# First stage of a hybrid decoder step: order of loads, of the dt copy and of the S5 states

### Which function is being tuned?

```python
xn = rmsnorm(h, p['norm_mix_g'])
proj = (xn @ p['w_in']).astype(f32)                       # D = 2048
z, xbc, dt_raw, u5, gate_b, gate_c, hv, upool = split_cols(proj, IN_SPLIT_SIZES)
xbc_full = jnp.concatenate([conv_prev.astype(f32), xbc], axis=1)
xbc_c = jax.nn.silu(causal_dwconv(xbc_full, p['ssd_conv_w'].astype(f32)) + p['ssd_conv_b'].astype(f32))
dt = jax.nn.softplus(dt_raw + p['ssd_dt_bias'].astype(f32))
...
abar = jnp.exp(lam * delta)                               # S5, complex
bbar = ((abar - 1.0) / lam)[..., None] * lax.complex(p['s5_b_re'].astype(f32), p['s5_b_im'].astype(f32))
bu = jnp.einsum('gnk,btgk->btgn', bbar, ug)
a_pow, hs = lax.associative_scan(_lin_combine, (jnp.broadcast_to(abar, bu.shape), bu), axis=1)
...
new_st = (xbc_full[:, -(SSD_CONV - 1):], ssd_new, s5_re, s5_im, sc_full[:, -(SC_CONV - 1):], pool_new)
# after it: cross-attention over 256 memory rows, an MLP of width 8192, a final norm
```

### What does the change do?

It changes these things:

- GpSimd's tables for the S5 output, the pool and the gate wait for the spread row scales; ScalarE loads the constants only after the third piece of the activations, and the first two groups of activation rows after the last piece.
- ScalarE copies dt from PSUM ahead of all squares.
- The transposed powers stand at steps 2 to 9 of the second u5 pair (before: 6 to 13), the transposes of u5 are done by pairs, and S5 states 0 and 1 at steps 13 and 15 of that pair; states 2 and 3 in the first x pair. Each state has two PSUM banks of its own. The first x pair waits for VectorE's state 1.
- On VectorE the table `rt` comes after dt and ahead of the states; the states become a function.
- The conv states are held as 3 rows of 6 values for each partition, so that the two stores have pieces of 72 bytes instead of 12; a small GpSimd copy gathers them.

```diff
@@ -308,7 +308,8 @@
-        sc4 = new("sc4", [P, NX, 4])
+        sc4 = new("sc4", [P, 4, NX])
+        xl3 = new("xl3", [P, 3, NX])
...
@@ -480,7 +481,8 @@
-        V_BANK = (2, 3)
+        V_BANK = ((4, 5), (6, 7), (2, 3), (0, 1))
+        U5P_BANK = (6, 7, 0, 1)
@@ -543,9 +545,10 @@
-            load(sc4[:, :, 0:3], io["state_conv"], s.st_in)
+            load(sc4[:, 0:3, :], io["state_conv"], s.st_in)
             step(pool.memset(bz[:], 0.0), s.zero)
             step(pool.memset(bct[:].rearrange("p a b -> p (a b)"), 0.0), s.zero)
+            pool.wait_ge(s.rsb_done, 1)
             for i in range(2):
                 load(cp_[i][:], io["s5_c"][i], s.row_in)
             load(poolw[:], io["pool_w"], s.row_in)
@@ -566,9 +569,10 @@
-                step(pool.tensor_copy(sc4[:, f, 3], xs[:, f, NM - 1]))
+                step(pool.tensor_copy(sc4[:, 3, f], xs[:, f, NM - 1]))
+                step(pool.tensor_copy(xl3[:, :, f].rearrange("p a b -> p b a"), xs[:, f, NM - 4:NM - 1]))
                 for i in range(4):
-                    tt(y if i == 0 else t, sc4[:, f, i], cvw[:, f, i], ALU.mult)
+                    tt(y if i == 0 else t, sc4[:, i, f], cvw[:, f, i], ALU.mult)
@@ -578,12 +582,12 @@
-            pool.wait_ge(s.dt_ask, 1)
+            pool.wait_ge(s.v_ev, 1)
             load(po[OB:OB + HIST, O_POOL:O_POOL + GW], io["state_pool"], s.pst_in)
             pool.wait_ge(s.x_ev, 8)
             own_conv(0, 4)
-            load(outs["xbc_p"], xs[:, :, NM - 4:NM - 1], s.po_out)
-            load(outs["xbc_s"], sc4[:, :, 1:4], s.po_out)
+            load(outs["xbc_p"], xl3[:], s.po_out)
+            load(outs["xbc_s"], sc4[:, 1:4, :], s.po_out)
@@ -643,7 +647,6 @@
             load(lam[:], io["s5_lam"], s.cst_in)
-            load(cst[:], io["consts"], s.cst_in)
@@ -660,16 +663,20 @@
-            act.wait_ge(s.cst_in, 32)
-            go(s5c[:, 0, :], lam[:, 2, :], ACT.Exp, s.s5_act)
             act.wait_ge(s.gain_in, 16)
             for i, (k0, k1) in enumerate(PIECES):
                 act.wait_ge(xt_in[i], 16)
                 for k in range(k0, k1, 2):
                     go(xt[:, k, :], xt[:, k, :], ACT.Copy, s.xa_rdy, scale=gains[:, 0, k:k + 1])
                 if i == 2:
-                    rows_in(0)
-                    rows_in(1)
+                    load(cst[:], io["consts"], s.cst_in)
+            rows_in(0)
+            rows_in(1)
+            act.wait_ge(s.cst_in, 32)
+            go(s5c[:, 0, :], lam[:, 2, :], ACT.Exp, s.s5_act)
+            act.wait_ge(s.dt_done, 1)
+            go(dtc[:, 0:HM], ps[:, 3, 0:HM], ACT.Copy, s.dtc_ev)
+            go(dtc[:, HM:NM], ps[:, 2, P:P + HM], ACT.Copy, s.dtc_ev)
             act.wait_ge(s.xv_rdy, 1)
             squares(0)
             squares(1)
@@ -683,9 +690,6 @@
             squares(4)
             act.wait_ge(s.rs_ask, 1)
             step(act.activation(rs[:, 0:NT + 1], rs[:, 0:NT + 1], ACT.Sqrt), s.rs_rdy)
-            act.wait_ge(s.dt_done, 1)
-            go(dtc[:, 0:HM], ps[:, 3, 0:HM], ACT.Copy, s.dtc_ev)
-            go(dtc[:, HM:NM], ps[:, 2, P:P + HM], ACT.Copy, s.dtc_ev)
             squares(5)
             squares(6)
             load(hh[:], io["hh"], s.hh_in)
@@ -699,11 +703,13 @@
-            act.wait_ge(s.u5_ev, 8)
-            go(u5t[:], u5c[:, :, O_OWN:NM], ACT.Copy, s.u5t_ev)
-            for t in range(NT):
-                act.wait_ge(s.u5p_done, t + 1)
-                go(u5p[:, t, :], ps[0:W, t % 2, :], ACT.Copy, s.u5p_ev)
+            for i in range(4):
+                if i == 2:
+                    act.wait_ge(s.u5_ev, 8)
+                    go(u5t[:], u5c[:, :, O_OWN:NM], ACT.Copy, s.u5t_ev)
+                act.wait_ge(s.u5p_done, i + 1)
+                go(u5p[:, 2 * (i % 2):2 * (i % 2) + 2, 256 * (i // 2):256 * (i // 2) + 256],
+                   ps[0:W, U5P_BANK[i], :].rearrange("p (a b) -> p a b", a=2), ACT.Copy, s.u5p_ev)
@@ -896,25 +902,23 @@
-            def turn_u5(t):
-
-                pe.wait_ge(s.u5_ev, 8)
-                if t >= 2:
-                    pe.wait_ge(s.u5p_ev, t - 1)
-                for f in range(4):
-                    i = pe.transpose(ps[0:W, t % 2, P * f:P * f + P], u5c[:, f, W * t:W * t + W], idn)
-                i.then_inc(s.u5p_done, 1)
+            def turn_u5(i):
+
+                p, hh_ = i // 2, i % 2
+                pe.wait_ge(s.u5_ev, 4 * p + 4)
+                for t in (2 * hh_, 2 * hh_ + 1):
+                    for f in range(2):
+                        x = pe.transpose(ps[0:W, U5P_BANK[i], 256 * (t % 2) + P * f:256 * (t % 2) + P * f + P],
+                                         u5c[:, 2 * p + f, W * t:W * t + W], idn)
+                x.then_inc(s.u5p_done, 1)
 
             def s5_state(q):
 
-                if q == 0:
-                    pe.wait_ge(s.u5p_ev, 4)
-                    pe.wait_ge(s.et_ev, 8)
-                else:
-                    pe.wait_ge(s.v_ev, q)
+                pe.wait_ge(s.u5p_ev, 2 * (q // 2) + 2)
+                pe.wait_ge(s.et_ev, 8)
                 for c in range(2):
                     for j in range(4):
-                        i = mm(ps[:, V_BANK[c], P * j:P * j + P], e_n[0:W, c, 4 * q + j, :],
+                        i = mm(ps[:, V_BANK[q][c], P * j:P * j + P], e_n[0:W, c, 4 * q + j, :],
                                u5p[0:W, :, 128 * q + 32 * j:128 * q + 32 * j + 32], True, True)
                 i.then_inc(s.v_done, 1)
 
@@ -961,11 +965,10 @@
             pe.wait_ge(s.rsb_ev, 3)
             pe.wait_ge(s.bc_ev, 3)
             pe.wait_ge(s.dt_ask, 1)
-            tiles_block(U_U5 + 2, U5_BANK[1], {6 + g: [(turn_powers, g)] for g in range(8)})
-            pe.wait_ge(s.u5_ev, 4)
-            pe.wait_ge(s.et_ev, 8)
-            tiles_block(U_X, X_BANK[0], {**{1 + t: [(turn_u5, t)] for t in range(NT)}, **{6 + 2 * q: [(s5_state, q)] for q in range(4)}})
-            pe.wait_ge(s.u5p_ev, 4)
+            tiles_block(U_U5 + 2, U5_BANK[1], {**{2 + g: [(turn_powers, g)] for g in range(8)}, 10: [(turn_u5, 0)], 11: [(turn_u5, 1)],
+                                                 13: [(s5_state, 0)], 15: [(s5_state, 1)]})
+            pe.wait_ge(s.v_ev, 2)
+            tiles_block(U_X, X_BANK[0], {2: [(turn_u5, 2)], 3: [(turn_u5, 3)], 5: [(s5_state, 2)], 7: [(s5_state, 3)]})
             pe.wait_ge(s.v_ev, 4)
             tiles_block(U_X + 2, X_BANK[1], {**{3 + 2 * f: [(s5_inputs, f)] for f in range(4)}, 12: [(turn_b_past,)]})
 
@@ -1450,6 +1453,91 @@
             v.wait_ge(s.sq_done, 5)
             row_scale(0, NT + 1)
 
+            v.wait_ge(s.rsb_done, 1)
+            for b, c0, c1, x in ((3, 0, 224, 0), (2, 224, 448, P), (2, 448, NM, 352)):
+                cp(rsb[:, c0:c1], ps[:, b, x:x + c1 - c0], s.rsb_ev)
...
+            def past_states(q):
+
+                v.wait_ge(s.v_done, q + 1)
+                w = slice(4 * q, 4 * q + 4)
+                A, B = (ps[:, V_BANK[q][i], :].rearrange("p (a t b) -> p a t b", a=4, t=NT) for i in range(2))
+                br, bi = (bp[i][:, w, :].unsqueeze(2).to_broadcast([P, 4, NT, 32]) for i in range(2))
...
+
+            v.wait_ge(s.s5b_in, 32)
             lr, li = lam[:, 0, :], lam[:, 1, :]
             tt(c[10], lr, lr, ALU.mult)
...
@@ -1471,91 +1559,11 @@
-            v.wait_ge(s.rsb_done, 1)
-            for b, c0, c1, x in ((3, 0, 224, 0), (2, 224, 448, P), (2, 448, NM, 352)):
-                cp(rsb[:, c0:c1], ps[:, b, x:x + c1 - c0], s.rsb_ev)
...
+            past_states(0)
+            past_states(1)
             u5_halves(1)
-            v.wait_ge(s.s5b_in, 32)
-            for q in range(4):
-                v.wait_ge(s.v_done, q + 1)
-                w = slice(4 * q, 4 * q + 4)
-                A, B = (ps[:, V_BANK[i], :].rearrange("p (a t b) -> p a t b", a=4, t=NT) for i in range(2))
-                br, bi = (bp[i][:, w, :].unsqueeze(2).to_broadcast([P, 4, NT, 32]) for i in range(2))
-                T4 = T_v[:].rearrange("p (a t) c b -> p a t c b", t=NT)
...
+            past_states(2)
+            past_states(3)
             cp(c[16], s5v[:, 0, :, NT - 1])
             cp(c[17], s5v[:, 1, :, NT - 1])
             for t in range(NT - 2, -1, -1):
@@ -1862,10 +1870,10 @@
-    "state_conv": (P, NX, 3), "state_sconv": (3, GW), "state_pool": (HIST, GW), "cache_kt": (2, P, 2048), "cache_v": (2, P, 2048),
+    "state_conv": (P, 3, NX), "state_sconv": (3, GW), "state_pool": (HIST, GW), "cache_kt": (2, P, 2048), "cache_v": (2, P, 2048),
...
```

More of the change, by code:

```diff
@@ L1451, in _ @@
             row_scale(0, NT + 1)
[L1453 to L1472, removed]
             v.wait_ge(s.rsb_done, 1)
@@ L1533, in _ @@
             stt(da[:], dtm[:], -1.0, rsm[:, 8:16].unsqueeze(1).to_broadcast([P, 5, NH]), ALU.mult, ALU.mult, s.da_rdy)
-            u5_halves(1)
-            v.wait_ge(s.s5b_in, 32)
-            for q in range(4):
+            def past_states(q):
                 v.wait_ge(s.v_done, q + 1)
                 w = slice(4 * q, 4 * q + 4)
```

(36 more changed lines are left out.)

### What does the profiler show before the change?

One profiled execution on the slowest core, in us unless ns is written; L12 is line 12 of the kernel. 1 busy time (PEld: TensorE's weight loads), 2 busy tenths in 40 slices (PEclk: granted clock), 3 DMA queues, 4 the chain that ended last, 5 costly groups with the idle time before them and its releaser, 6 DMA issues.

```text
span 1039.4 us, 10885 instructions; the slowest of 8 cores (1026.4 to 1039.4 us)
## 1 busy us (share of the span) xinstructions
PE 936.9 (90%) x4821; PEld 387.2 (37%) x4821; DVE 198.7 (19%) x405; ACT 101.4 (10%) x183; POOL 42.1 (4%) x79
## 2 busy tenths in 40 slices
PE   4448997899699978998999989999989999999996
PEld 3327886785243212234563222222222222222221
DVE  0345316788211202101100010101010100000001
ACT  1251120002011200010211000000000000000000
POOL 1101000004020100000000000000000000000000
PEclk9778998899899998999999999999999999999998
DMA  9983231115977999999999999999999999999991
GB/s 240 300 218 125 82 123 41 41 68 131 204 236 259 324 346 345 334 335 345 343 326 344 346 330 341 340 343 333 345 339 337 342 338 341 342 337 329 334 364 64
DMA packets 41183, 284.66 MB, mean 274 GB/s; under 512 B 5108, under 2 KB 5204, under 8 KB 7968
## 3 DMA queue, kind: packets, MB, share of 16 engines
q1 hardware_dynamic: 36864, 262.88, 76.1%
q0 software_dynamic: 2800, 13.13, 4.1%
q10 hardware_dynamic: 1472, 7.95, 2.7%
HBM read 281.92 MB, written 2.02 MB: 273 GB/s over the span
## 4 chain that ended last, share of the span: by engine, by line
PE 69%; DMA 22%; DVE 5%; ACT 2%; issue 1%; SPq 1%; DVEq 0%; ACTq 0%
PE ps L841 68%; DMA ring<-in_w 17%; DMA xt<-in_xt 3%; DMA xn<-in_xn 1%; DVE T_v L1393 1%; DVE s5r L1547 1%; DVE s5c L1393 1%; PE ps L1116 1%; ACT xn L659 0%; DVE hh L1393 0%; PE ps L896 0%; SPq L518 0%; DVE hid L1405 0%; ACT nat L643 0%; ACT junk L770 0%
## 5 line engine op out<-in xcount | busy, mean ns | idle before, releaser
L841 PE MATMUL ps<-ring,ta 128*32 128x512 f32 (+1 forms) x1280 | 235.3, 617 | 2.9 <-ACT nas L643 2.0
L841 PE MATMUL ps<-ring,hid 128*64 128x512 f32 (+1 forms) x1024 | 183.8, 605 | 0.6 <-DMA ring<-in_w 0.6
L841 PE MATMUL ps<-xt,ring 128*128 128x258 f32 (+1 forms) x608 | 146.0, 399 | 28.1 <-DMA ring<-in_w_bc 28.0
L841 PEld LDWEIGHTS ps<-xt,ring 128*128 128x128 f32 x608 | 119.8, 205 | 47.1 <-DMA ring<-in_w_bc 28.5
L841 PEld LDWEIGHTS ps<-ring,ta 128*32 128x32 f32 (+1 forms) x1280 | 52.2, 123 | 180.0 <-issue 168.3
L841 PEld LDWEIGHTS ps<-ring,hid 128*64 128x64 f32 (+1 forms) x1024 | 41.1, 122 | 141.7 <-issue 134.3
L841 PE MATMUL ps<-ring,tb 128*64 128x512 f32 (+2 forms) x416 | 79.6, 594 | 6.7 <-DMA ring<-in_w 6.1
L841 PE MATMUL ps<-ring,xt 128*80 128x512 f32 x160 | 76.9, 633 | 8.6 <-DMA ring<-in_w 8.6
L1393 DVE TENSOR_TENSOR hh<-hh,ps 128x512 f32<-128x512 f32 x6 | 4.1, 687 | 273.8 <-PE ps L841 273.7
L841 PE MATMUL ps<-ring,mx 128*64 128x512 f32 (+1 forms) x256 | 48.0, 620 | 8.4 <-DMA ring<-in_w 8.0
L841 PEld LDWEIGHTS ps<-ring,xt 128*80 128x80 f32 x160 | 24.8, 160 | 53.2 <-issue 43.2
(11 more groups left out here) (322 smaller groups left out, 553.2 us busy)
## 6 DMA issues: line engine op xcount, KB each, us to landing
ring<-in_w SPq DMA_DIRECT2D x236, 1024.0 KB, 18.2
ring<-in_w_mem SPq DMA_DIRECT2D x4, 1024.0 KB, 16.5
xn<-in_xn ACTq DMA_DIRECT2D x4, 896.0 KB, 19.3
xt<-in_xt SPq DMA_DIRECT2D x3, 1062.0 KB, 24.1
ring<-in_w_bc SPq DMA_DIRECT2D x4, 512.0 KB, 23.4
xn<-in_mem_n ACTq DMA_DIRECT2D x2, 1024.0 KB, 5.7
mem_t<-in_mem_t POOLq DMA_DIRECT2D x1, 2048.0 KB, 15.3
mem_n<-in_mem_n POOLq DMA_DIRECT2D x2, 1024.0 KB, 24.3
```

What stands on the lines that cost most here:

```text
L841: return pe.matmul(bank_ap, lhsT, rhs, start=start, stop=stop, skip_group_check=share)
```

### How fast was the old version?

| what | us |
|---|---|
| median of 3 runs (1040.02 to 1046.64) | 1042.76 |
| the profiled execution, its own time | 1041.21 |
| its span in the profile, slowest core | 1039.4 |
| TensorE busy | 936.9 (90%) |
| VectorE busy | 198.7 (19%) |
| ScalarE busy | 101.4 (10%) |

### What happened to the run time?

Faster: a run takes 3.6% less time than it did.

| | before | after |
|---|---|---|
| median, us | 1042.71 (1040.02 to 1046.64, 4 runs) | 1003.44 (1002.74 to 1004.95, 4 runs) |
| ratio to before, 95% interval | | 0.9636 (0.9612 to 0.9661) |
| span of the profiled execution, slowest core (core 2 in both) | 1039.4 | 1001.4 |
| TensorE busy | 936.9 | 925.3 |

The account below looks back on a forecast made before the run. In the first 200 us TensorE was taken as bound by what reaches it, not its own work. 1042.8 - 26 - 6 = 1011 us, with 3 us kept back, gave 1014 us, range 1002 to 1028 us.

Parts of the forecast that it names:

- sum of 1011 us: Whole kernel: 1042.8 us less 26 us for the first stage and 6 us for the S5 part.
- reserve of 3 us: Held back from the forecast gain for the row-scale chain, making the forecast 1014 us.
- S5 part: Idle 6.9 us between states and 3.66 us before S5 inputs go, new wait about 4 us: 6 us won.
- Loads and dt: Kernel start: last B/C weights land near 29 us instead of 47 us, dt ready near 39 us.
- the way to no gain: First stage: weights late as before, squares at 58 us, root about 94 us, new state wait: 1044 us; within 1% 0.10.
- The chain of the row scales: First stage: squares near 40 us, third rows' wait of 14.83 us halved, root near 69 us, TensorE waits about 9 us.
- The term of 26 us: First stage: row scales spread at 69.5 us instead of 95.94 us, 26 us won.
- GpSimd's copies and the 72-byte stores lie off the path.: Conv-state copies and stores on GpSimd: said to lie off the path, with no term in the sum.
- The rest: Everything behind the S5 part: the same stream of weights and products, only starting earlier.

### Why was the prediction nearly right in size and missed a cause?

The kernel went from 1042.71 us to 1003.44 us (ratio 0.9636, 0.9612 to 0.9661); the forecast was 1014 us, from a sum of 1011 us and a reserve of 3 us. The main cause is the first stage: TensorE spreads the row scales at 74.60 us instead of 95.94 us, 21.3 us of a lead of 38.0 us at the end, and that takes the new order of loads and the early dt copy together. Two waits for weights in the second own block brought 13.0 us, with the slow matmuls behind them, and the S5 part 7.6 us; 3.9 us were given back later, mostly before the MLP.

- **Loads and dt.** I said that the weights would land near 29 us and dt be ready near 39 us. The last B/C weights were used from 29.96 us and the dt products ended at 38.2 us. Right.
- **The two first-stage parts need each other.** As the way to no gain I had named late weights with the squares behind dt. With the old order of loads put back (constants, activation rows and GpSimd's tables early) the spread still came at 84.5 us. The root was late (84.3 us; 79.5 us in the kernel before), but not at the 94 us that I had named for that case, as the third group of rows kept ScalarE waiting 4.0 us instead of 12.5 us, and TensorE had its dt product and steps 3 to 9 behind it by then. So the early dt copy brings much by itself. The other way round the dependence holds: with the dt copy put back behind the root TensorE stood still for 32.94 us, and the spread came at 91.9 us in the mean of the eight cores, against 93.7 us in the kernel before with only the layout of the conv states changed. With both parts it came at 75.5 us.
- **The chain of the row scales.** This step failed in its size. The forecast had the squares start near 40 us, which was right (39.74 us), and halved the wait for the third group of rows, for less traffic; that put the root near 69 us and TensorE's new wait at 9 us. What it halved was the whole transfer of those rows, 14.83 us; it took 13.45 us, and the second group was now waited for too: ScalarE stood idle for 4.6 and 6.9 us, where it had once stood idle for 12.5 us. The root came at 74.3 us, TensorE had arrived at 56.8 us, and it waited 17.84 us. The term of 26 us was 21.3 us at the spread: 5.2 us from the earlier root, the rest because TensorE now has the dt product and steps 3 to 9 of the first u5 pair behind it when the root comes. Behind the wait the clock was low as well: the products from the spread to the first transposed powers took 18.9 us, and 15.6 us with the dt copy behind the root, where TensorE comes to them without a wait. These 3.4 us were in no term.
- **The S5 part.** I forecast 6 us, with a new wait of 4 us for VectorE's second state. It is 4.75 us, and the part won 7.6 us in the trace, net of the 3.4 us just named; with the S5 part as before in the changed kernel the time was 1008.83 us against 999.70 us for the changed kernel measured again: 9 us.
- **"GpSimd's copies and the 72-byte stores lie off the path."** This step failed. The forecast gave the stores no term and no reason. The stores of 72 bytes do lie off the path; those of 12 bytes, which they replace, did not. In the kernel before, they were issued at 244.87 and 258.54 us, and behind them the 1 MB weights on another queue came late: the DMA engines were 70% busy at 85 GB/s between 249 and 262 us, and TensorE waited 4.34 us and 4.27 us, with a granted clock of 0.54 behind the first wait. With only the two stores put back to 12 bytes, the changed kernel took 1005.84 us against 999.70 us: 6 us. With only the layout of the conv states changed (two stores and one load in pieces of 72 bytes, 6 times fewer), the kernel before took 1021.99 us against 1035.93 us, ratio 0.9866 (0.9834 to 0.9898): 14 us. The load may have a share in these 14 us, which was not measured alone: it left GpSimd 9 to 12 us earlier, and its tables with it.
- **The rest.** I let the whole lead go through to the end. It went from 41.9 us to 38.0 us. From the cross-attention on (400 us before, 359 us after) TensorE waited 10.1 us for weights instead of 6.7 us, in stretches where the DMA engines show a share of 1.00 and 340 GB/s: there the weights are as scarce as TensorE's time.

Each part undone alone in the changed kernel costs, by the ratios, 11 us (loads, 1009.72 us), 15 us (dt copy, 1014.18 us), 9 us (S5 part) and 6 us (stores). That is 41 us for a change that brought 37 us when measured again (1036.81 us to 999.70 us), since the first two need each other, so that undoing either loses a part of the same gain. That the time lay in the range is luck: with the stores left out alone, the sum of 1011 us would have come out at 998 us, below the lower end of 1002 us. The row scales, 5 us short of their term, and the 4 us given back partly cancelled that, and the measured time lies 1.4 us above the end.

The page "DMA: Bandwidth & Descriptors" of the Trainium skill, section "Rules for kernel authors", says that a non-contiguous last dimension costs one descriptor for each element and should be rearranged to be contiguous. The case here is a milder one: the last dimension was contiguous, but only 3 elements long (12 bytes), and the change makes runs of 18. The trace bears out that this matters for stores of 9 KB (12.82 us and 15.56 us of GpSimd's idle time around them before, 0.21 us after). The page's section "SWDGE vs HWDGE vs iDMA" says that an engine takes turns between the queues; no run here shows how the small pieces held up the weights inside an engine. The profile books the time from 245 to 262 us on the packets of the weights (72.4% for their queue, 0.4% for GpSimd's), so the small packets themselves look cheap. VectorE was busy for 12.42 of the 13 us from 249 to 262 us, and for 12.35 of 13 us in the like stretch after; whether its work makes the small pieces slower was not tried.

### What carries over to other kernels?

Ask of every small transfer not only who waits for it but in how many pieces it goes and what shares the DMA engines with it at that moment: here 18 KB of stores in 12-byte pieces cost 6 us in the changed kernel, and with a load of 9 KB up to 14 us in the kernel before, because they ran beside weights that were just in time. When a stall on one engine's program order is taken away, time the next input of the same block as well: the wait of 18.1 us for dt became one of 17.8 us for the row scales, seven steps later. And a change can be worth little alone and more beside another in the same chain (the new order of loads moved the spread by 1.8 us without the early dt copy, by 9.2 us with it), so undo them one by one before dropping either. Compare all cores: one core's trace showed the spread unmoved by the new layout, where the mean of the eight lay 4 us earlier.

### What did the runs show of the hardware?

- Stores of 9 KB in 12-byte pieces, issued by GpSimd, went with weight transfers of 1 MB that took 17.7 us from issue to landing (median of core 2 from 225 to 290 us), against 7.1 us with 72-byte pieces in the same stage. With nothing but the stores put back in the changed kernel, the medians of the eight cores were 11.0 to 15.1 us, against 5.8 to 8.3 us. DMA share and GB/s side by side show such a stretch: 0.70 and 85, against 0.71 and 214 in the like stretch of the kernel after.
- Transfers of this kind hold up GpSimd's queue: beside the two stores the next instructions were issued after 12.82 and 15.56 us of idle time. A load of 9 KB in 12-byte pieces was itself issued at 12.3 to 15.5 us on the eight cores, and at 3.6 us in 72-byte pieces. Small pieces are not the only reason for such gaps: one of 9.84 us stood between loads of 256 KB in the kernel after.
- After a stall the clock costs extra. Behind the wait of 17.84 us the 12 small products of the row scales took 3.19 us instead of 1.72 us, and the granted clock was 0.50 from 75 to 80 us. The lower level is 1.2 GHz. The page "TensorE: Matmul & The Clock Gate" of the Trainium skill, section "What's actually happening", has the idle array at 1.2 GHz and a busy one at 2.4 GHz; these rows agree with that.
